# Second layer opened by a gate unit, GLU value and gate in shared units, convolution in four parts, odd cores kept running

## What was changed

The stream of layer 1 is now `gc` 0, four `vg` units, `gc` 1, `out1` 0 and 1. A `vg` unit holds 1024 GLU value columns and the 1024 gate columns that belong to them, so that value and gate of one channel lie in one bank, 64 partitions apart. ScalarE writes the sigmoid of the gate half (partitions 64 to 127), and VectorE scales the value half (0 to 63) and multiplies it with that, straight out of PSUM; the separate value tile is gone. Each of the four results is turned, and convolved in a part of 8 blocks of 128 channels (before: two parts of 16). The two sums over channels move from chunks 9 and 16 of `gc` 1 to chunks 24 and 30. The sums for the second RMS norm move from chunk 12 to 16. The odd cores run 55 dependent VectorE multiplications of one partition by 20480 elements, and then end. The diff leaves out renamed semaphores, new sizes of SBUF areas and the host's packing of the weights.

```diff
+HOLD = 55
...
-         "val": (2, 32), "gate": (2, 32), "gc": (2, 32), "out1": (2, 32)}
-STAGES = (("q", 0), ("kv", 0), ("ga", 0), ("gb", 0), ("u", 0), ("out0", 0), ("out0", 1), ("val", 0), ("gate", 0),
-          ("val", 1), ("gate", 1), ("gc", 0), ("gc", 1), ("out1", 0), ("out1", 1))
+         "vg": (4, 32), "gc": (2, 32), "out1": (2, 32)}
+STAGES = (("q", 0), ("kv", 0), ("ga", 0), ("gb", 0), ("u", 0), ("out0", 0), ("out0", 1), ("gc", 0), ("vg", 0),
+          ("vg", 1), ("vg", 2), ("vg", 3), ("gc", 1), ("out1", 0), ("out1", 1))
...
+                def turn_half(bank, g, *waits):
+
+                    def task():
+                        for s, n in waits:
+                            pe.wait_ge(s, n)
+                        for b in range(4):
+                            tr = nc.tensor.transpose(ps[:, bank, 64 * b:64 * b + 64],
+                                                     sg[0:64, g, P * b:P * b + P], mats[0:64, MATS.index("ident"), 0:64])
+                        tr.then_inc(u_turned, 1)
+                    return task
+
+                def glu_turns(i, j0, *waits):
+
+                    return {j0: [turn_half(7, 0, (u_ready, 3 * i + 1), waits[0])],
+                            j0 + 1: [turn_half(6, 1, (u_ready, 3 * i + 2), waits[1])],
+                            j0 + 3: [turn_half(7, 2, (u_ready, 3 * i + 3), (uT_ready, 3 * i + 1))]}
+
+                unit("gc", 0, 0, h1, every[1:], free=((h_ready, 3),), ready={0: (h1T_ready, 3), 16: (h1T_ready, 6)}, hooks={
                     3: [turn(7, h[:, 0, 1, :], h_turned, (h_ready, 4), (h1T_ready, 2))],
                     4: [turn(6, h[:, 1, 1, :], h_turned, (h_ready, 5), (h1T_ready, 3))],
                     6: [turn(7, h[:, 2, 1, :], h_turned, (h_ready, 6), (h1T_ready, 4))],
-                    12: [hidden_sums]})
-                unit("gate", 0, 3, h1, every, free=((h_ready, 6),))
-                unit("val", 1, 0, h1, every, free=((val_out, 3),), hooks={
-                    4: [turn(7, sg[:, 0, :], u_turned, (u_ready, 1), (h1T_ready, 6))],
-                    6: [turn(6, sg[:, 1, :], u_turned, (u_ready, 2), (rms1_out, 1))],
-                    8: [turn(7, sg[:, 2, :], u_turned, (u_ready, 3), (uT_ready, 1))]})
-                unit("gate", 1, 3, h1, every, free=((sig_done, 3),))
-                unit("gc", 0, 0, h1, every[1:], free=((val_out, 6),), hooks={
-                    3: [turn(6, sg[:, 0, :], u_turned, (u_ready, 4), (uT_ready, 2))],
-                    4: [turn(7, sg[:, 1, :], u_turned, (u_ready, 5), (uT_ready, 3))],
-                    6: [turn(6, sg[:, 2, :], u_turned, (u_ready, 6), (uT_ready, 4))]})
-                unit("gc", 1, 3, h1, every[1:], free=((sig_done, 6),), hooks={
-                    3: [turn(7, sgc[:, 0, :], c_turned, (gate_c, 1), (uT_ready, 5))],
-                    4: [turn(6, sgc[:, 1, :], c_turned, (gate_c, 2), (uT_ready, 6))],
-                    9: [channel_sums(y, 7, ln_mean_mm, (conv_done, 2), (cT_ready, 1))],
-                    16: [channel_sums(sqc, 6, ln_var_mm, (ln_squared, 1), (cT_ready, 2))]})
+                    16: [hidden_sums]})
+                unit("vg", 0, 3, h1, every, free=((h_ready, 6),), hooks={
+                    3: [turn(7, sgc[:, 0, :], c_turned, (gate_c, 1), (h1T_ready, 6))],
+                    4: [turn(6, sgc[:, 1, :], c_turned, (gate_c, 2), (rms1_out, 1))]})
+                unit("vg", 1, 0, h1, every, free=((gate_c, 2),), hooks=glu_turns(0, 4, (cT_ready, 1), (cT_ready, 2)))
+                unit("vg", 2, 3, h1, every, free=((u_ready, 3),), hooks=glu_turns(1, 4, (uT_ready, 3), (uT_ready, 2)))
+                unit("vg", 3, 0, h1, every, free=((u_ready, 6),), hooks=glu_turns(2, 4, (uT_ready, 6), (uT_ready, 5)))
+                unit("gc", 1, 3, h1, every[1:], free=((u_ready, 9),), hooks={
+                    **glu_turns(3, 3, (uT_ready, 9), (uT_ready, 8)),
+                    24: [channel_sums(y, 7, ln_mean_mm, (conv_done, 4), (uT_ready, 12))],
+                    30: [channel_sums(sqc, 6, ln_var_mm, (ln_squared, 1), (uT_ready, 11))]})
...
-                unit("out1", 0, 0, yc, every[1:], free=((gate_c, 2),), onto=lambda g: h[:, g, 0, :],
+                unit("out1", 0, 0, yc, every[1:], free=((u_ready, 12),), onto=lambda g: h[:, g, 0, :],
...
-            with dve.If(dve.value_load(works_in, min_val=0, max_val=1) == 1):
+            works = dve.value_load(works_in, min_val=0, max_val=1)
+            with dve.If(works == 0):
+                idle = raw[0:1, :, :]
+                nc.vector.memset(idle, 0.0).then_inc(held, 1)
+                for i in range(HOLD):
+                    dve.wait_ge(held, i + 1)
+                    nc.vector.tensor_tensor(idle, idle, idle, ALU.mult).then_inc(held, 1)
+                dve.wait_ge(held, HOLD + 1)
+            with dve.If(works == 1):
...
-                def glu(n):
+                def glu(i):
+
+                    bank = 3 - 3 * (i % 2)
                     for g in range(GROUPS):
-                        dve.wait_ge(val_out, GROUPS * n + g + 1)
-                        dve.wait_ge(sig_done, GROUPS * n + g + 1)
-                        nc.vector.tensor_tensor(sg[:, g, :], vv[:, g, :], sg[:, g, :], ALU.mult).then_inc(u_ready, 1)
-
-                def convolve(n):
-                    dve.wait_ge(uT_ready, GROUPS * (n + 1))
-                    for f in range(8):
-                        k0 = 16 * n + 2 * f
-                        first = uT[:, n, 2 * f:2 * f + 2, OWN - NEW - TAPS + 1:OWN]
+                        dve.wait_ge(sig_done, GROUPS * i + g + 1)
+                        nc.vector.scalar_tensor_tensor(sg[0:64, g, :], ps[0:64, bank + g, :], root1[0:64, 2, g:g + 1],
+                                                       sg[0:64, g, :], ALU.mult, ALU.mult).then_inc(u_ready, 1)
+
+                def convolve(i):
+                    dve.wait_ge(uT_ready, GROUPS * (i + 1))
+                    for f in range(4):
+                        k0 = 8 * i + 2 * f
+                        first = uT[:, i % 2, 2 * f:2 * f + 2, OWN - NEW - TAPS + 1:OWN]
                         windows = bass.AP(first.tensor, first.offset, [first.ap[0], first.ap[1], (1, NEW), (1, TAPS)])
                         taps = col("dww", TAPS * k0, 2 * TAPS).rearrange("p (k s) -> p k s", k=2).unsqueeze(2)
-                        i = after(nc.vector.tensor_tensor(prod, windows, taps.broadcast_to([P, 2, NEW, TAPS]),
-                                                          ALU.mult))
-                        dve.wait_ge(dve_step, i)
-                        i = after(nc.vector.tensor_reduce(y[:, k0:k0 + 2, :], prod, AX.X, ALU.add))
-                        dve.wait_ge(dve_step, i)
-                    yn = y[:, 16 * n:16 * n + 16, :]
-                    nc.vector.tensor_tensor(yn, yn, blocks("dwb", 16 * n, 16, NEW), ALU.add).then_inc(conv_done, 1)
-
-                for n in range(2):
-                    glu(n)
-                    convolve(n)
+                        i_ = after(nc.vector.tensor_tensor(prod, windows, taps.broadcast_to([P, 2, NEW, TAPS]),
+                                                           ALU.mult))
+                        dve.wait_ge(dve_step, i_)
+                        i_ = after(nc.vector.tensor_reduce(y[:, k0:k0 + 2, :], prod, AX.X, ALU.add))
+                        dve.wait_ge(dve_step, i_)
+                    yn = y[:, 8 * i:8 * i + 8, :]
+                    nc.vector.tensor_tensor(yn, yn, blocks("dwb", 8 * i, 8, NEW), ALU.add).then_inc(conv_done, 1)
+
+                for i in range(4):
+                    glu(i)
+                    convolve(i)
...
-                def value(n):
-                    act.wait_ge(chunks_used, end("val", n))
-                    if n:
-                        act.wait_ge(u_ready, GROUPS * n)
+                def gate(i):
+                    act.wait_ge(chunks_used, end("vg", i))
+                    if i:
+                        act.wait_ge(u_turned, GROUPS * i)
+                    bank = 3 - 3 * (i % 2)
                     for g in range(GROUPS):
-                        nc.scalar.activation(vv[:, g, :], ps[:, g, :], ACT.Copy, scale=rstd1(g))\
-                            .then_inc(val_out, 1)
-
-                def gate(n):
-                    act.wait_ge(chunks_used, end("gate", n))
-                    if n:
-                        act.wait_ge(u_turned, GROUPS * n)
-                    for g in range(GROUPS):
-                        nc.scalar.activation(sg[:, g, :], ps[:, 3 + g, :], ACT.Sigmoid, scale=rstd1(g))\
-                            .then_inc(sig_done, 1)
-
-                def glu_t(n, *banks):
-                    for g, bank in enumerate(banks):
-                        act.wait_ge(u_turned, GROUPS * n + g + 1)
-                        nc.scalar.activation(by_strip(uT[:, n, :, :], 0, g), turned(bank), ACT.Copy)\
+                        nc.scalar.activation(sg[0:64, g, :], ps[64:128, bank + g, :], ACT.Sigmoid,
```

(36 more changed lines are left out.)

## The computation

```python
CHUNK, N_META, A_HEADS, CONV_WIDTH, D = 64, 16, 32, 31, 4096      # x is (1, 256, 4096) float32

# layer 0 (even)
z = rms_norm(h, norm_g[0]) @ w_in_ab                                # 4096 -> 8704
q, k, v, gate_a, u_b, gate_b = split(z)
y_a = window_attention(q, k, v, rel_bias, attn_sinks) * silu(gate_a)
y_b = multiscale_pool(u_b, w_pool, pool_scale) * silu(gate_b)
h = h + concatenate([y_a, y_b]) @ w_out_ab

# layer 1 (odd)
z = rms_norm(h, norm_g[1]) @ w_in_c                                 # 4096 -> 3 * 4096
val, glu_gate, gate_c = split(z, 3)
u = val * sigmoid(glu_gate)
y = causal_depthwise_conv(u, dw_w, width=31) + dw_b                 # over positions
yn = (y - mean(y)) * rsqrt(var(y) + EPS) * ln_g + ln_b              # over channels
h = h + (silu(yn) * silu(gate_c)) @ w_out_c

return rms_norm(h, final_norm_g)[:, N_META:]
```

## The kernel as it stood

| | before |
|---|---|
| median time | 1335.09 us (3 runs, 1330.45 to 1335.99) |
| profiled execution: its own time / span of its slowest core | 1325.14 us / 1323.1 us |
| spans of cores 0, 2, 4, 6 | 1296.9, 1298.6, 1323.1, 1309.7 us |
| spans of the odd cores | 6.9 to 7.4 us |
| PE, DVE, ACT busy | 1204.6 (91%), 287.3 (22%), 83.2 (6%) us |
| chain that ended last | PE 65%, DMA 33% |
| read from HBM | 491.66 MB, 372 GB/s over the span |

### Its profile

One profiled execution on the slowest core, in us unless ns is written; L12 is line 12 of the kernel. 1 busy time (PEld: TensorE's weight loads), 2 busy tenths in 40 slices (PEclk: granted clock), 3 DMA queues, 4 the chain that ended last, 5 costly groups with the idle time before them and its releaser, 6 DMA issues.

```text
span 1323.1 us, 22838 instructions; the slowest of 8 cores (6.9 to 1323.1 us)
## 1 busy us (share of the span) xinstructions
PE 1204.6 (91%) x10998; PEld 407.5 (31%) x10998; DVE 287.3 (22%) x269; ACT 83.2 (6%) x164; POOL 12.0 (1%) x10
## 2 busy tenths in 40 slices
PE   6999899999999987689999999999999879987876
PEld 1337623333333321122223333333333224321211
DVE  3500164433000000000010000079301991200000
ACT  1100011121100100000010000000001000100000
POOL 0000210000000000000000000000000000000000
PEclk9999999999999998889999999999999999999998
DMA  9999479989999995579999999999999999999996
GB/s 370 426 423 395 177 269 359 347 329 357 380 394 403 421 370 192 206 286 371 370 367 376 407 409 407 410 379 417 411 410 405 428 428 427 427 427 426 427 428 276
DMA packets 36092, 494.18 MB, mean 373 GB/s; under 512 B 4128, under 2 KB 4256, under 8 KB 5920
## 3 DMA queue, kind: packets, MB, share of 16 engines
q1 hardware_dynamic: 34848, 486.29, 90.7%
q10 hardware_dynamic: 1152, 6.43, 1.2%
HBM read 491.66 MB, written 1.05 MB: 372 GB/s over the span
## 4 chain that ended last, share of the span: by engine, by line
PE 65%; DMA 33%; SPq 1%; ACT 1%; issue 0%; DVE 0%; ACTq 0%
PE ps L338 59%; DMA raw<-w_stream 33%; PE ps L467 1%; PE ps L381 1%; PE ps L397 1%; PE ps L450 1%; PE ps L385 1%; PE ps L383 1%; PE ps L412 0%; SPq L280 0%; PE ps L422 0%; PE ps L437 0%; PE ps L438 0%; PE ps L423 0%; SPq L286 0%
## 5 line engine op out<-in xcount | busy, mean ns | idle before, releaser
L338 PE MATMUL ps<-raw,own 128*32 128x512 f32 x5632 | 617.8, 594 | 22.8 <-DMA raw<-w_stream 22.8
L338 PE MATMUL ps<-raw,attn 128*32 128x512 f32 x2560 | 304.1, 623 | 67.3 <-DMA raw<-w_stream 66.9
L338 PEld LDWEIGHTS ps<-raw,own 128*32 128x32 f32 x5632 | 183.5, 110 | 429.1 <-issue 394.8
L338 PE MATMUL ps<-raw,work 128*32 128x512 f32 x1536 | 168.5, 599 | 15.6 <-DMA raw<-w_stream 15.6
L338 PEld LDWEIGHTS ps<-raw,attn 128*32 128x32 f32 x2560 | 80.2, 114 | 281.7 <-issue 176.5
L338 PEld LDWEIGHTS ps<-raw,work 128*32 128x32 f32 x1536 | 51.1, 111 | 131.0 <-issue 114.3
L729 DVE TENSOR_TENSOR work<-attn,cols 128x3968 f32<-128x3968 f32 x16 | 68.7, 4292 | 31.3 <-ACT attn L887 30.8
L732 DVE TENSOR_REDUCE attn<-work 128x128 f32<-128x3968 f32 x16 | 68.6, 4286 | 0.5
L720 DVE TENSOR_TENSOR work<-work 128x512 f32<-128x512 f32 x6 | 3.8, 688 | 207.6 <-ACT work L881 207.6
L696 DVE TENSOR_TENSOR work<-ps,work 128x512 f32<-128x512 f32 x6 | 3.8, 684 | 159.5 <-PE ps L338 159.5
L687 DVE TENSOR_TENSOR attn<-ps,attn 128x512 f32<-128x512 f32 x3 | 1.9, 685 | 153.9 <-PE ps L450 153.9
(11 more groups left out here) (116 smaller groups left out, 333.1 us busy)
## 6 DMA issues: line engine op xcount, KB each, us to landing
raw<-w_stream SPq DMA_DIRECT2D x228, 2048.0 KB, 18.5
raw<-w_stream SPq DMA_DIRECT2D x4, 1024.0 KB, 14.7
work<-x_t SPq DMA_DIRECT2D x8, 416.0 KB, 16.7
attn<-bias_in ACTq DMA_DIRECT2D x1, 2496.0 KB, 54.0
work<-rows_in ACTq DMA_DIRECT2D x1, 1536.0 KB, 13.4
cols<-cols_in ACTq DMA_DIRECT2D x1, 1076.0 KB, 33.3
work<-gf_in ACTq DMA_DIRECT2D x1, 512.0 KB, 21.8
out_t<-work SPq DMA_DIRECT2D x2, 256.0 KB, 2.5
```

The lines of the kernel that those rows point to most:

```text
L338: mm = nc.tensor.matmul(ps[TG * s:TG * s + TG, bank + i, :], stationary(j, s, g), raw[:, c % RING, STRIP * s:STRIP * s + STRIP], start=j = ...
```

## Timing with the edit

Change in run time: -5.4%.

| | changed kernel |
|---|---|
| median time | 1262.05 us (4 runs, 1261.5 to 1262.64); before, beside it: 1334.96 us (1330.45 to 1335.99) |
| ratio | 0.946, 95% interval 0.9438 to 0.9482 |
| span of the slowest core | 1259.8 us |
| chain that ended last | PE 82%, DMA 15% |

The account below looks back on a forecast made before the run. The weight stream sets the end, with PE full and pacing it in the GLU units. 1335 - 7 for the lead spent twice = 1328 us, or 1326 us with the chance of a lifted dip; range 1290 to 1342.

Parts of the forecast that it names:

- the part counted as nothing: Odd cores' 55 VectorE operations, estimated to last 1220 us and end before the workers: no effect on the time.
- one chance in five for more: Odd cores' operations lift the 237 GB/s stretch: up to 45 us on that core, some 30 us of the kernel back.
- the dip: Weight stream's 237 GB/s stretch; lifting it returns up to 45 us on that core, 30 us of kernel, chance one in five.
- The lead spent twice: Second layer: gate unit ahead of GLU units spends landed chunks, ring refills behind it; two to four chunks, say 7 us.
- the ring hides the late normalisation: At the first output unit, starting some 8 us late: the ring's ten chunks should hide the delay.
- strongest way to a slower end: Two channel sums and late normalisation fill the ring; queue pauses 10 us, kernel takes 1345 us; slower had chance 0.14.

## Afterwards

### Why the prediction was wrong

**The main cause is the part counted as nothing.** This is the step that failed. The prediction took the odd cores' 55 VectorE operations for idle work, with one chance in five for more, and gave 1326 us (1290 to 1342) where the changed kernel takes 1262.05 us (ratio 0.946, 0.9438 to 0.9482). With these operations alone added to the kernel before, it takes 1263.74 us against 1326.8 us on the same chip (ratio 0.9522, 0.9501 to 0.9543). When an odd core ends, the weight stream of the worker beside it is disturbed some hundreds of us later. With core 3 alone ending after 7 us its neighbour, core 2, has a span of 1311.4 us and the other workers 1254.7 to 1259.9 us; its stream runs at 212 GB/s from 380 to 460 us, where core 0's runs at 415. With all odd cores ending near 416 us the workers have no low stretch (one where PE waits for a stream far under 400 GB/s) ahead of that, three of the four have two behind it and the fourth one, and the kernel takes 1343.0 to 1347.4 us. So what helps is that the odd cores end at 1211 us: the first disturbance seen came some 100 us behind such an end, and the workers are done about 50 us behind it.

**What the profile before had to tell, and how it was passed over.** The prediction cited a stretch of 110 us on core 4, from 490 to 600 us, in which the stream ran at 237 GB/s, called it a dip and asked for no cause. Three things ask for one. PE waited for the stream there while the mean busy share of the DMA engines was 0.63, so neither PE nor the engines as a whole were the limit. Each worker had such a stretch at another time, at other places of the same program, so that it was not the work; core 6 had it from 360 to 440 us. And the executions agreed within 0.5% (1330.45 to 1335.99 us), so it was not rare. The workers run one program and differ in little but their tokens, so the cause was to be looked for outside it. In the kernel before, first a window of core 6 and then two lines of PE's timeline on core 4, the first from the low stretch and the second behind it:

```profile
380.00:420.00 40.00, 29.71 (x227) 7.53 (x220) 0.00 (x0) 0.00 (x0) 0.00 (x0) 0.86 0.57 212
```

```profile
522.00 7.05 PE L338 MATMUL ps<-raw,attn 128*32 128x512 f32 x48 [2.97 <-DMA raw<-w_stream]
...
596.96 5.36 PE L338 MATMUL ps<-raw,attn 128*32 128x512 f32 x48
```

**The price of the dip was sized too small.** From the one stretch, at most 45 us on core 4 and some 30 us of the kernel were to come back; 63 us did (1326.8 to 1263.74). The stretch was cut too short: on core 4 the stream ran at 309 GB/s from 480 to 720 us, and at 399 with the operations alone added, which is (399 - 309) / 399 x 240 = 54 us. There is also an earlier disturbance on two of the four workers: on core 4 the window from 160 to 200 us ran at 288 GB/s before and runs at 366 in the changed kernel, and the 2.5 MB bias load landed after 54.0 us, now after 25.0. The 30 us have no working in the prediction; they are near the 26 us by which core 4 was longer than the shortest worker. That would be a bound only if the other workers had nothing to get back, but each had a low stretch of its own, and with the operations alone added all four end at 1261.0 to 1262.3 us. PE also pays twice: behind the waits of some 3 us its granted clock fell from 2.4 to 1.2 GHz for a while, so that 48 matmuls took 7.05 us there and 5.36 us elsewhere, and the mean clock over 490 to 600 us was 0.86 of full speed; it is 1.00 now. The sum has a slip as well: one chance in five of 30 us is 6 us, which takes 1328 us to 1322 and not to 1326. Windows of core 4, two of the kernel before and then one with the operations alone added:

```profile
160.00:200.00 40.00, 34.59 (x320) 11.02 (x324) 27.90 (x42) 5.21 (x14) 10.07 (x3) 0.96 0.77 288
...
480.00:720.00 240.00, 206.29 (x1720) 58.28 (x1724) 10.49 (x21) 5.83 (x14) 0.00 (x0) 0.94 0.81 309
```

```profile
480.00:720.00 240.00, 240.00 (x2220) 73.61 (x2216) 9.61 (x19) 8.96 (x18) 0.00 (x0) 1.00 0.99 399
```

**The lead spent twice was a right mechanism.** The lead is what has landed in the ring ahead of PE. A gate unit, which PE goes through faster than the stream delivers, now stands ahead of the GLU units and one behind them, so that the lead can be spent, refilled and spent again; some 7 us were forecast from it. In the changed kernel PE goes through the opening gate unit without a wait for the stream until 650 us, and then waits some 1.3 us for each pair of chunks until 684 us: the lead is spent there, and again from 1049 us on. From 614 to 800 us the stream of core 4 runs at 426 GB/s, and at 402 in the old order with the odd cores kept on. Where the end of the chain is not in the way (with most of the last convolution part filled in instead of computed, and the sums earlier) the kernel takes 1255.09 us, 8.7 us under the 1263.74 us of the old order with the odd cores kept on; the two were measured on different chips, so the 8.7 us are good to a few us. That this is near 7 us is in part luck. The 7 us were worked out for a core that enters the layer with its lead used up by the low stretch, and that stretch is gone. With the low stretches still there (the new order alone, odd cores ending after 7 us) the executions spread from 1311.0 to 1341.05 us and show no gain or loss of this size.

**That the ring hides the late normalisation was wrong.** The prediction saw the first output unit start 8 us late and trusted the ring of ten chunks to cover it. PE did wait 6.7 us for the product with the normalised convolution. The two sums over channels, 7.36 us of PE each, stand close ahead of it, so that PE used few chunks and the ring had no free places to fill. From 1095 to 1115 us the stream ran at 267 GB/s on core 0 and 298 on core 4, and at 429 with the short last part: 6.1 to 7.6 us of stream. With the short part and the earlier sums 4.7 us came back, 1259.78 to 1255.09 us on one chip. So the new order gives back about half of what it gains. The net is 2 to 4 us, 1262.05 us in one measurement and 1259.78 in another against 1263.74; the changed kernel's own two medians lie 2.3 us apart, so the net is not shown to be more than that scatter. This pause is the mechanism that the prediction had named as its strongest way to a slower end. It had its size nearly right, 10 us of pause against 6.1 to 7.6, but put it at nothing in the sum.

**Where the limit now lies.** In the last stretch the stream runs at 427 GB/s with a busy share of 1.01. The Trainium skill, HBM Reference, Specifications, says that a core which streams alone gets about 425 GB/s, set by its 16 DMA engines, and that two streaming cores of a pair get about 358 each; the trace agrees with the first (427), and the odd cores kept on move 0 GB/s, so that they don't take the share. It is not the sharing of HBM that makes the difference here: the neighbour that runs costs nothing, and the one that has ended does.

**What stays open.** What exactly disturbs the stream after the end. In the troughs 0 to 33 GB/s are left and one packet at a time is under way (28.9 of 80 us on the disturbed core), so one DMA engine of sixteen is late; why it is late is not shown. The Trainium skill, DMA: Bandwidth & Descriptors, Where 436 GB/s comes from, says that there are 32 DMA engines, 16 for each core, and that they are joined two to one on 16 ports. If such a port joins engines of both cores, traffic of the ended core's side could reach its neighbour's stream; that is a guess, and no run here shows such traffic, as an ended core's records end with it. It also was not tried whether a core that stays on with no engine busy would do as well. That the rate held up for about 100 us after the operations had stopped speaks for the end itself and not for their activity, but does not settle it.

### What to carry to other kernels

When some cores of the chip have no work, look at the stream of their neighbours: a stretch in which the worker waits for DMA, the engines' mean busy share is low, and each core has it at another time, is a sign that the cause lies outside the kernel's program. Try once to keep the idle cores from ending until shortly before the workers do, with work that touches no HBM. When a reorder spends the ring's lead, add up all that stops the consumer just behind it (sums, normalisation, the wait at the next unit) and compare the sum with the ring in us before calling it hidden.

### What the runs showed that I had not expected

An odd core that has ended can disturb its neighbour twice. With the odd cores ending at 416 us the stream was low some 100 to 220 us behind that on three workers, and again 320 to 600 us behind it on all four, for some 60 to 100 and 80 to 120 us. With core 3 alone ending early the one worker beside it lost 51 to 57 us. A VectorE multiplication of one partition by 20480 elements took 21.5 us (1183.20 us for 55), a little under the 22 us scaled from 3968 elements.
